# Stick-breaking cumulative sums: two fp32r products of split softplus values in place of one fp32 product

**Trace summary.** One profiled execution on the slowest core, in us unless ns is written; L12 is line 12 of the kernel. 1 busy time (PEld: TensorE's weight loads), 2 busy tenths in 40 slices (PEclk: granted clock), 3 DMA queues, 4 the chain that ended last, 5 costly groups with the idle time before them and its releaser, 6 DMA issues.

```text
span 3061.8 us, 48189 instructions
## 1 busy us (share of the span) xinstructions
PE 2947.9 (96%) x20354; PEld 2389.2 (78%) x20354; DVE 1370.2 (45%) x1833; ACT 641.5 (21%) x1047; POOL 2344.5 (77%) x1877
## 2 busy tenths in 40 slices
PE   8999999999899999999899999999998999999996
PEld 7888877776678888888788888777766788888884
DVE  4221233786646562211762213337765555622137
ACT  1000124654310020000310002255542100200021
POOL 8988796653169989988899987867431798998875
PEclk9999999999999999999999999999999999999998
DMA  4332342121123333333233323421210233333322
GB/s 136 104 97 97 95 128 74 45 58 35 30 63 97 124 98 109 97 97 96 90 97 104 96 97 97 124 63 45 56 44 18 81 97 124 101 103 99 96 86 87
DMA packets 201491, 266.65 MB, mean 87 GB/s; under 512 B 12304, under 2 KB 130428, under 8 KB 201276
## 3 DMA queue, kind: packets, MB, share of 16 engines
q1 hardware_dynamic: 194624, 243.51, 26.2%
q10 hardware_dynamic: 6652, 20.05, 1.8%
HBM read 257.22 MB, written 6.29 MB: 86 GB/s over the span
## 4 chain that ended last, share of the span: by engine, by line
PE 80%; POOL 8%; DVE 7%; ACT 2%; issue 2%; DMA 1%; POOLq 0%; SPq 0%; DVEq 0%; ACTq 0%
PE ps L880 70%; POOL w_lo L1206 4%; POOL w_hi L1203 4%; PE ps L448 1%; PE ps L1079 1%; PE ps L1057 1%; PE ps L1073 1%; PE ps L1086 1%; PE ps L432 0%; PE ps L1125 0%; PE ps L442 0%; DVE hT_lo L1709 0%; PE ps L927 0%; DVE ln_small L1738 0%; PE ps L573 0%
## 5 line engine op out<-in xcount | busy, mean ns | idle before, releaser
L1203 POOL TENSOR_TENSOR w_hi<-w_raw,zero 128x512 fp32r<-128x512 f32 (+2 forms) x936 | 1082.8, 1157 | 610.9 <-PE ps L880 568.8
L1206 POOL TENSOR_TENSOR w_lo<-w_raw,w_hi 128x512 fp32r<-128x512 f32 (+2 forms) x936 | 1289.0, 1377 | 73.3
L880 PE MATMUL ps<-hT_hi,w_hi 128*128 128x512 f32 (+1 forms) x2368 | 927.4, 392 | 15.5 <-POOL w_lo L1206 12.7
L880 PE MATMUL ps<-hT_hi,w_lo 128*128 128x512 f32 (+1 forms) x2368 | 905.7, 382 | 0.0
L880 PE MATMUL ps<-hT_lo,w_hi 128*128 128x512 f32 (+1 forms) x2368 | 905.5, 382 | 0.0
L880 PEld LDWEIGHTS ps<-hT_hi,w_hi 128*128 128x128 f32 x2368 | 443.6, 187 | 127.0 <-POOL w_lo L1206 22.5
L880 PEld LDWEIGHTS ps<-hT_hi,w_lo 128*128 128x128 f32 x2368 | 443.7, 187 | 88.5
L880 PEld LDWEIGHTS ps<-hT_lo,w_hi 128*128 128x128 f32 x2368 | 444.1, 188 | 84.5 <-issue 2.9
L1781 DVE TENSOR_TENSOR act_raw<-silu,ps 128x512 f32<-128x512 f32 x88 | 59.9, 681 | 619.5 <-PE ps L880 619.5
L880 PE MATMUL ps<-w_hi,aT_hi 128*128 128x512 f32 x704 | 274.6, 390 | 0.0
L880 PE MATMUL ps<-w_lo,aT_hi 128*128 128x512 f32 x704 | 274.0, 389 | 0.0
(11 more groups left out here) (311 smaller groups left out, 3439.2 us busy)
## 6 DMA issues: line engine op xcount, KB each, us to landing
w_raw<-in_w_in SPq DMA_DIRECT2D x104, 512.0 KB, 3.6
w_raw<-in_ffn_wg SPq DMA_DIRECT2D x176, 256.0 KB, 2.8
w_raw<-in_ffn_wu SPq DMA_DIRECT2D x176, 256.0 KB, 3.1
w_raw<-in_ffn_wd SPq DMA_DIRECT2D x88, 512.0 KB, 3.5
w_raw<-in_w_in SPq DMA_DIRECT2D x96, 128.0 KB, 2.3
w_raw<-in_w_out SPq DMA_DIRECT2D x16, 512.0 KB, 3.6
w_raw<-in_ple_gate SPq DMA_DIRECT2D x16, 512.0 KB, 3.6
ln_rows<-in_ln_g ACTq DMA_DIRECT2D x8, 512.0 KB, 3.9
```

Of the source, the lines that this page charges most:

```text
L880: ins = nc.tensor.matmul(o, l_, r_, start=first, stop=last, skip_group_check=into is not None)
L1203: nc.gpsimd.tensor_tensor(w_split[0][:, q, kk, 0:w], w_raw[:, r, kk, 0:w], zero[:, 0:1].to_broadcast([P, w]), ALU.add).then_inc(*step("w_h ...
L1206: nc.gpsimd.tensor_tensor(w_split[1][:, q, kk, 0:w], w_raw[:, r, kk, 0:w], w_split[0][:, q, kk, 0:w].bitcast(F32), ALU.subtract).then_inc( ...
```

**Old kernel.**

- time, median of 3 runs: 3066.68 us (3065.16 to 3068.31)
- the profiled execution: its own time, its span: 3063.57 us, 3061.8 us
- busy share of TensorE matmul, VectorE, ScalarE, GpSimd: 96%, 45%, 21%, 77%
- TensorE's mean granted clock, as a share of full speed: 0.995
- chain that ended last: PE 80%, POOL 8%, DVE 7%
- of that: L1079, the cumulative sums: 1%
- TensorE busy, 449 to 560 us, of L1079 alone: 17.59 us
- TensorE busy, 450 to 560 us (110 us): 109.11 us
- GpSimd busy, 450 to 560 us: 71.50 us
- one dense fp32r product of 512 columns to the next: 0.227 us

**Task.**

```python
m = jnp.where(mask, -jax.nn.softplus(z), 0.0)          # z: scaled q.k, blocks of 128 keys
within = jnp.einsum('bhqnj,ij->bhqni', m, incl_upper)  # sums inside a block of keys
carry = jnp.einsum('bhqm,nm->bhqn', jnp.sum(m, axis=-1), later)
att = jnp.where(mask, jnp.exp(z + within + carry[..., None]), 0.0)
```

**Change tried.** Softplus is computed as before, then VectorE rounds it to fp32r (`sp_hi`) and subtracts to get the rest (`sp_lo`). The triangle and the -1 block are copied to fp32r once a layer. Each fp32 product becomes two fp32r products. VectorE's wait for the previous head's sums moves behind the mask. One filler step moves from the end of a head to ahead of the sums.

```diff
+                sp_part = [sb(o2, "sp_hi", [P, 1280], F32R), sb(o2, "sp_lo", [P, 1280], F32R)]
+                sp_ones = sb(o2, "sp_ones", [P, 2, P], F32R)
...
+        def sp_cols(kb):
+            at = P * (0, 4, 7, 9)[kb]
+            return slice(at, at + SEQ - kb * P)
...
-                    advance(fill, 16)
+                    advance(fill, 17)
                     for kb in range(3, -1, -1):
                         pe.wait_ge(*after("sb_sp", L, h, kb))
                         for k2 in range(kb, 4):
-                            ins = nc.tensor.matmul(zb[kb][:, k2 * P:SEQ], cons[:, K_NTRI if k2 == kb else K_NONE, :],
-                                                   sb_sp[:, k2, k2 * P:SEQ], start=False, stop=k2 == 3, skip_group_check=True)
+                            for part in range(2):
+                                ins = nc.tensor.matmul(zb[kb][:, k2 * P:SEQ], sp_ones[:, int(k2 > kb), :], sp_part[part][:, sp_cols(k2)],
+                                                       start=False, stop=k2 == 3 and part == 1, skip_group_check=True)
                         ins.then_inc(*step("sb_logit", L, h, kb))
...
-                    advance(fill, 8)
+                    advance(fill, 7)
...
+                v.tensor_copy(sp_ones[:, :, :], cons[:, K_NTRI:K_NTRI + 2, :])
...
                         now("sb_ln", L, h, kb)
-                        if h:
-                            now("sb_logit", L, h - 1, 0)
                         v.scalar_tensor_tensor(sb_sp[:, kb, cols], b[:, cols], 0.0, sb_e[:, kb, cols], ALU.max, ALU.add).then_inc(
                             *step("sb_sp0", L, h, kb))
                         now("sb_sp0", L, h, kb)
-                        v.tensor_tensor(sb_sp[:, kb, diag], sb_sp[:, kb, diag], cons[:, K_CAUSAL, :], ALU.mult).then_inc(
-                            *step("sb_sp", L, h, kb))
+                        chain(v.tensor_tensor(sb_sp[:, kb, diag], sb_sp[:, kb, diag], cons[:, K_CAUSAL, :], ALU.mult))
+                        if h:
+                            now("sb_logit", L, h - 1, 0)
+                        chain(v.tensor_copy(sp_part[0][:, sp_cols(kb)], sb_sp[:, kb, cols]))
+                        v.tensor_tensor(sp_part[1][:, sp_cols(kb)], sb_sp[:, kb, cols], sp_part[0][:, sp_cols(kb)].bitcast(F32),
+                                        ALU.subtract).then_inc(*step("sb_sp", L, h, kb))
```

More of the change, by code:

```diff
@@ L204, in build @@
             sb_sp, sb_att = y_raw[:, 1, :, :], y_raw[:, 2, :, :]
+            with ExitStack() as o2:
+                sp_part = [sb(o2, "sp_hi", [P, 1280], F32R), sb(o2, "sp_lo", [P, 1280], F32R)]
+                sp_ones = sb(o2, "sp_ones", [P, 2, P], F32R)
             o3 = ExitStack()
```

**Outcome.** New time over old: 1.0114, so slower.

The kernel takes 3100.3 us after the change (median, 3097.4 to 3104.4) against 3066.2 us before: a ratio of 1.0114, with a 95% interval of 1.0102 to 1.0126. It is 34 us slower. The profiled execution took 3102.2 us and has a span of 3100.0 us.

The account below looks back on a forecast made before the run. TensorE was taken to set the time in both layers' attention, unless it waits for VectorE. Heads 0 and 1 each 1 us later, head 2 3.9 later, head 3 1.5 gained: about +4.4 us per layer, some 9 in all, 3075 us (3062 to 3084).

Parts of the forecast that it names:

- the size of VectorE's added work: Four casts and four subtractions per head, ahead of the products that need them: taken as 6.5 us over four blocks.
- the lower bound: VectorE's added operations per head at best, 0.42 and 0.69 us at 512 columns: 3 us over four blocks.
- the upper bound: VectorE's added operations per head by the median lengths: about 9 us over four blocks.
- the medians of 1.33 and 1.41 us: Median times of a cast and a subtraction of 512 columns on VectorE, probably because GpSimd splits weights at the same time.
- the 1.1 us for the last block's products: Products of a head's last block, half of the columns, added after VectorE's 6.5 us: head 0 ends at 470.5 us.
- the old group of ten products: A head's ten fp32 products for the cumulative sums on TensorE, 2560 columns: 4.5 us.
- The gain from cheaper products: Twenty fp32r products on TensorE take about 2.3 us: some 2 us less per head, 16-17 us over eight heads.
- Head 3 was to gain 1.5 us: Attention head 3 has slack, so it was to gain 1.5 us.
- Head 2 was rightly seen as the worst: Head 2 ends at 534.5 instead of 530.6 us, 3.9 us later, as VectorE got its logarithms late.
- The strongest way to a faster kernel: VectorE's added work near 3 us per head; heads 0, 1, 3 gain 2 us each: about 3055 us; faster by over 0.2%: 0.16.

Follow-up runs that it names:

- the fp32r products alone: The changed kernel without VectorE's casts and subtractions per head, its products reading two constant blocks written once a layer: 3062.9 us, ratio 0.9988 to the kernel before.

**Why the prediction was right in direction and too low.**

The main cause of the 34 us: VectorE's four casts and four subtractions per head made the chain from softplus to the sums longer, by 8.2 us in head 0. TensorE had too little filler for that, waited 29.7 us in all for the subtractions, and ran products behind the waits at a granted clock of 0.50. With VectorE's part alone, the ten fp32 products of before kept, the kernel took 3099.7 us, against 3100.3 us with the whole change and 3066 us before. With the whole change and GpSimd's splitting of the HGRN2 weights, which runs during the attention, cut to one column of each tile ("GpSimd quiet" below) it took 3062.4 us, while the kernel before stayed at 3064.7 us with the same cut: what makes VectorE's part dear is that its operations wait for GpSimd's. A cast of 128 columns that began 0.21 us after a GpSimd operation ended 0.09 us after it.

The Trainium skill, page "SBUF — State Buffer", section "Who interferes with whom", says that VectorE shares a port pair with GpSimd: a VectorE instruction with two inputs in SBUF contends with a GpSimd instruction that reads SBUF, and a cast can enter modes in which the one that issues second "fully blocks". The trace agrees: beside GpSimd operations of 1.07 and 1.29 us the cast of 128 columns took 0.95 us and the subtraction 1.39 us, and with GpSimd quiet they took 0.23 and 0.30 us.

- Slower was forecast, by about 9 us (3075 us, range 3062 to 3084), because VectorE would be late. That mechanism was right.
- The step that failed first is the size of VectorE's added work, taken as 6.5 us per head between bounds of 3 and 9. It measured 8.2 us in heads 0 and 1, 6.7 in head 2 and 8.1 in head 3, in both layers: 5 us per layer more than was put in, 10 us in all. With GpSimd quiet the eight operations took 3.3 us, close to the lower bound. The 9 us of the upper bound is neither what the medians of 1.33 and 1.41 us give by columns (6.9 us over 1280) nor by count (11.0 us for four blocks). In head 0 five of the eight operations took 0.95 to 1.39 us, about as long as one GpSimd operation there (1.04 to 1.47 us), at 128 columns as at 384. So their count weighs more than their columns; no run varied the count by itself.
- The second step that failed was missing from the sum: the 1.1 us for the last block's products, and the dense products behind them, were priced at full clock. After a wait of 2.79 us in head 0 they ran at 0.50 of the clock, and the last block took 2.4 us. With TensorE kept busy by products of zeros in its waits the clock stayed at 1.00 and the kernel took 3086.1 us, so this was 14 us.
- A smaller step: the old group of ten products was priced by the length of its records, 4.5 us, and not by the 4.25 us to the next product. That is 2 us over eight heads. The forecast's 9 us, with 10 us for the size of VectorE's work and these 2 us, make 21 us, against 20 us measured with the clock held up; with 14 us for the clock they make 35 us, against 34 us.
- The gain from cheaper products was taken as 2 us per head. With the fp32r products alone, one head followed the other 1.5 us sooner: the new group took 2.72 us, not 2.3.
- Head 3 was to gain 1.5 us, as it had slack. Its chain was 1.6 us longer than was put in, and it waited 1.98 us for the last block in layer 1.
- Head 2 was rightly seen as the worst: it waited 2.08, 2.37 and 0.36 us for blocks 2, 1 and 0 in layer 1, where heads 0 and 1 waited 3.5 and 4.3 us in all.
- The strongest way to a faster kernel was that casts and subtractions run near their best, for 3055 us. With GpSimd quiet they did, and the time was 3062.4 us. What was overlooked is the next limit: in head 3 TensorE then waited 2.98 us per layer for masked weights, which stand on VectorE behind the HGRN2 rates, which wait for ScalarE.

**What to carry to other kernels.**

Work moved from a full engine to a half-idle one is not free when the half-idle one stands ahead of it: compare the time from the input to the first use with the work that covers it, not the busy shares. Price small casts, and VectorE operations with two inputs in SBUF, beside a working GpSimd by the length of the GpSimd operation that each may wait out: here five of eight in a head did. A wait on TensorE may cost more than its length, since products behind it can run at half clock: 14 of the 34 us here. And filler moved ahead of the use took back 27 of the 34 us here without any change to the work.

**What the runs showed of the hardware that was not expected.**

- TensorE's granted clock fell from 1.00 to 0.50 once in each head of the changed kernel, in or just behind waits of 1.46 to 2.79 us amid dense work at 1.00. Not every such wait did it: in head 1 of layer 1 the wait of 2.79 us left it at 1.00, and it fell in the next, of 1.46 us; with VectorE's part alone five of the eight heads kept 1.00 through waits of up to 2.55 us. In head 0 it was 1.00 again from 475.2 us, 1.5 us after the end of the group. The Trainium skill, page "TensorE: Matmul & The Clock Gate", section "What's actually happening", says that the clock is gated to half by idleness and that activity releases it; the trace agrees in both levels.
- Products of zeros were enough to keep the clock at 1.00 through the same waits.
- VectorE's softplus step, with one input from PSUM and one from SBUF, was not lengthened by GpSimd: 0.29 us for 128 columns and 0.68 us for 512, with GpSimd at work and quiet alike. Beside them casts of 256 columns took up to 1.33 us, 4.6 times their shortest, and masks up to 0.94 us, 3.2 times.
